# Decoder block on eight cores: residual on VectorE, norm row spread later, channel sums in one product, wide first picks, more warm-up

## The chip, the cores and the metric

The kernel runs on the 8 cores of one Trainium2 chip. Each core works alone on 64 of the 512 tokens and nothing is exchanged between them. The metric is the device time of the slowest core, in microseconds (us). The kernel before takes 338.14 us (median of three runs, 337.68 to 339.6).

## What is computed

One layer of a decoder, with a PEER feed-forward part. With D = 1024:

```
h = RMSNorm(x)
q, k, v, g, u_val, u_gate, gate_A, gate_B = split(h @ w_in)
A = (swish(g) * GroupNorm(retention(rot(q), rot(k), v))) @ w_ret
B = swish(LayerNorm(causal_conv31(u_val * sigmoid(u_gate)))) @ w_conv + b
x = x + (sigmoid(gate_A) * A + sigmoid(gate_B) * B) @ w_out
hn = RMSNorm(x)
scores = (hn @ w_query) . sub_keys          # 8 heads, two lists of 128 keys each
16 best experts of 128 x 128 per token and head, from the 16 best of each list
x = x + sum over the experts of gelu(hn . u[e]) * gate * v[e]
out = RMSNorm(x)
```

The rows u[e] and v[e] lie side by side in one table in HBM, so that an expert is one row of 8 KB. A core fetches 64 tokens x 128 experts = 8192 such rows, 67 MB, which is by far the most that it moves; its weights, keys and inputs are 39.5 MB.

## The kernel before

Every engine has its program written out by hand, and semaphores join them. TensorE's order is fixed by a list of jobs (`JOBS`); each job gets one of eight PSUM banks in turn, and `start(job)` waits until the engine that read the bank's last content has freed it. `done(engine, job)` waits for TensorE's job.

The first part, the mixers. SP issues all weight loads in one queue: 34 loads of 1 MB (`load(i)`) into ten and then fourteen slots. A load waits until the job that read the slot last is done (`LOAD_AFTER`), and all later loads stand behind it. TensorE starts with matmuls on zeros (`warm`, `WARM = (4, 6)`: four ahead of the first transposes of x, six behind them), then the products Q, UV, the transposes XT of the earlier tokens, CS, UG, K, GR, GA, the retention scores SC and G, the channel means CM, RO, GB with the channel variances CV and the transposes YT inside it, PA, PB, MT (transposes of the mixed rows), WO (product with w_out). The means over 512 channels are products with `mean512`, a 128 x 128 tile filled with 1/512 (`channel_sum`, L523): the four blocks of channels are summed in PSUM by four matmuls of 64 columns each. The residual x is added by TensorE: four matmuls with the identity open WO's banks (L570), and WO's product adds to them. `spread_param(0)` (L521) is a thin product that copies the row of weights of the second norm to all partitions; ScalarE moves it to SBUF (`param_out(0)`), and VectorE reads it when it makes `hn` at L1038. ScalarE and VectorE then split `hn` in two parts (`hsplit`), for the products that spread it over the experts.

The second part, the experts, in four stages of two heads (s = 0 to 3) with two halves of eight experts each (`sub`). TensorE makes the queries QT, their transposes QX and scores PS. VectorE finds the eight best of each list (`rank_first`), of their sums, and the numbers of the eight experts (`pick(s, 0)`): for each rank k one instruction at L1116 compares `iota` with the position of rank k, multiplies with the candidate's number and sums over the 20 candidates. One product TI transposes the numbers (`across`), VectorE casts them to `idx` (`take_experts`), and GpSimd starts a gather for each of 64 tiles g (128 rows, 1 MB, L845). There are eight slots for gathered rows, so gather g + 8 waits until TensorE has used tile g. For each tile TensorE spreads `hn` over the rows (BC, `spread_rows`, L631), VectorE multiplies and sums (`dot`, L1164), ScalarE applies Gelu (L787), VectorE writes the weights (`weigh`), and TensorE adds the tile's v rows to the result (V, `add_rows`, L640). The first index list of eight tiles comes from `pick(0, 0)`; the tiles come from HBM in their order, and the last two are fetched in halves (L855). Stage 0 stands in line as: VectorE rank_first, pick(0, 0), take_experts(0), rank_second, pick(0, 1), gates(0), then the dots; TensorE match(0), query(1), across(0), match(1), spread_rows(0) and (1), the product that opens the result's bank (L657), query(2), across(1), query(2, 1), gates_across(0), match(2).

Every matmul here is fp32, and the profile counts two instructions for each.

Of the kernel before, what the change touches and what calls it, by code (L numbers as in the profile page):

```python
# [18 lines left out]
P = 128  # L19
# [10 lines left out]
CH = 4  # L30
# [61 lines left out]
Z_SLOTS = 8  # L92
WARM = (4, 6)
SINGLES = 4
# [6 lines left out]
JOBS += [("GB", 0), ("CV", 0), ("GB", 1), ("GB", 2), ("YT", 0), ("GB", 3)]  # L101
JOBS += [("PA", 0), ("PA", 1), ("PB", 0), ("PB", 1), ("MT", 0), ("RW", 0), ("MT", 1), ("WO", 0), ("WO", 1)]
JOBS += [("HT", 0), ("HT", 1), ("QT0", 0), ("MS", 0), ("QT0", 1), ("QX", 0), ("PS", 0)]
JOBS += [("QT1", 0), ("QT1", 1), ("TI", 0), ("QX", 1), ("PS", 1), ("BC", 0), ("BC", 1)]
JOBS += [("QT2", 0), ("TI", 1), ("QT2", 1), ("TG", 0), ("QX", 2), ("PS", 2)]

# [57 lines left out]
def build(nc, xw, weights, table, keys, consts, params, rowp, rope, out):  # L164
# [3 lines left out]
    def at(name, shape, kb, dt=F32):  # L168
        return nc.alloc_sbuf_tensor_at(name, shape, dt, offset=base + int(kb * KB))
# [51 lines left out]
    prm = more("prm", [P, N_PARAM])  # L221
    picked = at("picked", [P, TOPK, NCAND], top[0], BF16)
    val = more("val", [P, CH, CW])
    sg = more("sg", [P, CH, CW])
# [32 lines left out]
    pair = more("pair", [P, 2, T])  # L257
    rrow = more("rrow", [P, P])
    small = more("small", [P, 48])
    rd = more("rd", [P, WT, H])  # L260
# [35 lines left out]
    def sem(name):  # L296
        return ctx.enter_context(nc.semaphore(name))
# [22 lines left out]
    idx_done, dot_done, weigh_done, rstf_done, fin_done, eps_done = (sem(n) for n in ("idx_done", "dot_done", "weigh_done", "rstf_done", "fin_done", "eps_done"))  # L320

    rw_done, cs_done, rd_done, cmask_done = (sem(n) for n in ("rw_done", "cs_done", "rd_done", "cmask_done"))
    krot_done, sel_done, zero_done, pair_done = (sem(n) for n in ("krot_done", "sel_done", "zero_done", "pair_done"))
# [19 lines left out]
    def _(sp):  # L343
# [12 lines left out]
        load(1)  # L356
        sp.dma_start(cst[:, P:], consts).then_inc(cst_in, 16)
        load(2)
        sp.dma_start(thin_rope[:, :], rope).then_inc(rope_in, 16)
        for tt in range(WT - 1):  # L360
            load_x(tt)
        for i in range(3, 6):
            load(i)
# [14 lines left out]
    def _(pe):  # L378
# [144 lines left out]
        def channel_sum(job, src):  # L523
            b = start((job, 0))
            for ch in range(CH):
                mm = pe.matmul(b[:, 0:T], mean512[:, :], src[:, ch, :], start=(ch == 0), stop=(ch == CH - 1))
            end(mm)

# [36 lines left out]

        for piece in range(2):
            b = start(("WO", piece))
            for half in range(2):
                cols = half * HD + piece * 2 * P
                pe.matmul(b[half * T:(half + 1) * T, 0:2 * P], ident[:, T:], xr[:, WT - 1, cols:cols + 2 * P], start=True, stop=False)  # L570
        spread_param(0)
        pe.wait_ge(mix_done, 2)
# [6 lines left out]
        for piece in range(2):  # L579
            project_piece("WO", mixed, DC, 2, piece, fresh=False)  # L580

# [67 lines left out]
        query(1, 1)  # L649
        across(0)  # L650
        match(1)
        pe.wait_ge(sel_done, 2 * TOKS)
        pe.wait_ge(lo_done, 1)
        pe.wait_ge(zero_done, 1)
        spread_rows(0)
        spread_rows(1)
        pe.matmul(psum[:, ACC, :], ident, x1[:, :], start=True, stop=False)  # L657
        query(2, 0)
        across(1)
        query(2, 1)  # L660
# [25 lines left out]
    def _(act):  # L686
# [17 lines left out]
        act.wait_ge(r2_done, 1)  # L704
        act.activation(rst3, r2[:, WT - 1:WT], ACT.Sqrt).then_inc(rt3_done, 1)
        for tt in range(WT - 1):
            act.wait_ge(sq_done, tt + 1)
            squares(tt)
# [34 lines left out]
        for part in range(2):  # L743
            copy_out(("MT", part), mixT[:, 2 * part:2 * part + 2, :, :].rearrange("p j h n -> p (j h n)"), n=2 * P).then_inc(mixT_done, 1)
            free(("MT", part), mixT_done, part + 1)
        param_out(0)
        def mean_root(i, dst, signal):
# [9 lines left out]
        mean_root(0, rst1, rt1_done)  # L757
        act.wait_ge(hn_done, 1)
        act.activation(hsplit[:, 0, :], hn[:, :], ACT.Copy).then_inc(hi_done, 1)

# [4 lines left out]
        def scores_out(s):  # L765

            if s >= 2:
                done(act, ("QX", s - 2))
            done(act, (f"QT{s}", 1))
            act.wait_ge(rst1_done, 1)  # L770
            act.activation(wide(qrow[:, s % 2, :, :]), bank((f"QT{s}", 0))[:, 0:2 * P], ACT.Copy, scale=rst1).then_inc(qrow_done, 1)
            free((f"QT{s}", 0), qrow_done, s + 1)
            copy_out(("QX", s), wide(qT[:, s, :, :]), n=2 * P).then_inc(qT_done, 1)
            free(("QX", s), qT_done, s + 1)
            if s:
                copy_out(("PS", s), wide(sc[:, s, :, :]), n=2 * NKEY).then_inc(sc_done, 1)
                free(("PS", s), sc_done, s)

        for s in range(STAGES - 1):
            if s == 2:  # L780
                exp(0)
            scores_out(s)
        for k, batch in enumerate(BATCHES):
# [75 lines left out]
    def _(dve):  # L859
# [119 lines left out]
        dve.wait_ge(conv_done, TAPS * CH)  # L979
        dve.tensor_tensor(cc[:, :, :], cacc[:, :, :], bc(bank(("CM", 0))[:, 0:T], 1, CH), ALU.subtract).then_inc(cc_done, 1)  # L980
        free(("CM", 0), cc_done, 1)

# [9 lines left out]
        done(dve, ("CV", 0))  # L992
        dve.tensor_scalar(csd[:, :], bank(("CV", 0))[:, 0:T], LN_EPS, None, ALU.add).then_inc(cvar_done, 1)
        free(("CV", 0), cvar_done, 1)
        dve.wait_ge(gs_done, 1)
# [20 lines left out]
        for part, cols in enumerate(pieces):  # L1016
# [3 lines left out]
            dve.tensor_tensor(mix[:, cols], mixa[:, cols], mixb[:, cols], ALU.add).then_inc(mix_done, 1)  # L1020

        for part, cols in enumerate(pieces):
            done(dve, ("WO", part))
            dve.tensor_copy(x1[:, cols], bank(("WO", part))[:, 0:2 * P]).then_inc(x1_done, 1)
            free(("WO", part), x1_done, part + 1)
# [10 lines left out]
        dve.wait_ge(rst1_done, 1)  # L1036
        dve.wait_ge(rw_done, 1)
        dve.scalar_tensor_tensor(hn[:, :], x1[:, :], rst1, RP("g_ffn"), ALU.mult, ALU.mult).then_inc(hn_done, 1)  # L1038
        dve.wait_ge(hi_done, 1)
        dve.tensor_tensor(hsplit[:, 1, :], hn[:, :], hsplit[:, 0, :].bitcast(F32), ALU.subtract).then_inc(lo_done, 1)  # L1040

# [70 lines left out]
        def pick(s, sub):  # L1112

            n = (CAND_8, NCAND)[sub]
            for k in range(sub * RANKS, (sub + 1) * RANKS):
                n_k = step(dve.scalar_tensor_tensor(picked[:, k, 0:n], C("iota")[:, 0:n], pf[:, s, k:k + 1], cande[:, s, 0:n], ALU.is_equal, ALU.mult,  # L1116
                                                    accum_out=expert[:, s, k:k + 1]))
            dve.wait_ge(dve_step, n_k)
            dve.tensor_tensor(spread[:, s, 0, sub, :, :], bc(expert[:, s, sub * RANKS:(sub + 1) * RANKS], 1, 2 * TOKS), mask, ALU.mult).then_inc(spread_done, 1)
# [33 lines left out]
        take_experts(0)  # L1153
        rank_second(0)
        pick(0, 1)
        gates(0)

# [155 lines left out]
```

## Time and profile before

| | before |
|---|---|
| median of three runs | 338.14 us |
| profiled execution | 338.56 us |
| span of its slowest core (core 3) | 336.7 us |
| spans of the eight cores | 330.8 to 336.7 us |
| busy on core 3: PE, DVE, ACT, POOL | 80%, 55%, 16%, 22% of the span |
| moved by core 3 | 106.89 MB, 317 GB/s over the span |
| chain that ended last: PE, DMA, DVE | 44%, 42%, 7% of the span |

The page of the profile cuts the span in 40 slices of 8.4 us and writes each engine's busy share in tenths:

```profile
PE   8799999999999869579795796768766586577564
DVE  2205599981321385688557874896543444344352
PEclk9879999999999987977989789778589877985987
DMA  6999999999999939999999999999999999999970
GB/s 200 294 356 337 344 344 343 338 347 327 342 330 335 342 106 297 308 339 337 344 341 335 341 340 347 338 313 345 326 345 348 333 335 351 345 341 340 314 280 34
```

PE is TensorE, DVE VectorE, ACT ScalarE, POOL GpSimd. PEclk is the clock granted to TensorE in tenths of the full 2.4 GHz; DMA is the mean busy share of the core's 16 DMA engines. TensorE has little idle time in the first fourteen slices, VectorE is busy in parts, and the DMA row is at nine in all slices but the first, one in the middle and the last. The profiled execution's time is 1.86 us more than the span of its slowest core.

### The profile page before, as it was taken

What the parts mean: (1) busy time and instruction counts of PE and PEld (TensorE: products, weight loads), DVE (VectorE), ACT (ScalarE), POOL (GpSimd) and SP (SyncE); (2) the same over time, 40 slices, a digit from 0 to 9 for tenths busy, and PEclk for the clock granted to TensorE, in tenths of its full rate; (3) what the DMA queues carried; (4) which work ended last, traced back from release to release, by engine and by line L of the source; (5) the groups of instructions that cost most, each with busy time, mean ns of one, the idle gap of its engine ahead of it and who ended that gap; (6) DMA issues with size and microseconds to landing.
All of it is one profiled execution on the core that took longest, in us unless ns stands there. A gap on an engine that the chain in (4) does not pass through costs nothing.

```text
span 336.7 us, 4647 instructions; the slowest of 8 cores (330.8 to 336.7 us)
## 1 busy us (share of the span) xinstructions
PE 270.1 (80%) x1618; PEld 130.0 (39%) x1618; DVE 184.1 (55%) x719; ACT 55.6 (16%) x112; POOL 74.8 (22%) x98
## 2 busy tenths in 40 slices
PE   8799999999999869579795796768766586577564
PEld 6798644788345445212332231222211221122110
DVE  2205599981321385688557874896543444344352
ACT  4033004023501412230004000120000000000003
POOL 2000036000030035222422244224224233242200
PEclk9879999999999987977989789778589877985987
DMA  6999999999999939999999999999999999999970
GB/s 200 294 356 337 344 344 343 338 347 327 342 330 335 342 106 297 308 339 337 344 341 335 341 340 347 338 313 345 326 345 348 333 335 351 345 341 340 314 280 34
DMA packets 16066, 106.89 MB, mean 317 GB/s; under 512 B 1798, under 2 KB 2310, under 8 KB 3756
## 3 DMA queue, kind: packets, MB, share of 16 engines
q0 software_dynamic: 9504, 67.11, 58.8%
q1 hardware_dynamic: 6252, 39.10, 34.4%
q10 hardware_dynamic: 288, 0.39, 0.3%
q8 instruction: 13, 0.21, 0.2%
q14 instruction: 9, 0.07, 0.1%
HBM read 106.33 MB, written 0.26 MB: 317 GB/s over the span
## 4 chain that ended last, share of the span: by engine, by line
PE 44%; DMA 42%; DVE 7%; issue 2%; ACT 2%; POOL 1%; SPq 0%; DVEq 0%; POOLq 0%; ACTq 0%
DMA rows<-table,idx 33%; PE psum L419 10%; PE psum L640 6%; PE psum L407 5%; DMA rows<-table,last_idx 5%; PE psum L515 4%; PE psum L489 4%; DVE rows L1164 4%; DMA wslot<-weights 4%; PE psum L434 3%; PE psum L631 3%; POOL rows L845 1%; PE psum L542 1%; PE psum L504 1%; PE psum L621 1%
## 5 line engine op out<-in xcount | busy, mean ns | idle before, releaser
L1164 DVE SCALAR_TENSOR_TENSOR rows<-rows,psum 128x1024 f32<-128x1024 f32 x64 | 78.1, 1221 | 60.0 <-DMA rows<-table,idx 54.9
L631 PE MATMUL psum<-hsplit,sel 64*128 64x512 f32 x256 | 53.8, 510 | 49.3 <-DVEq L873 49.3
L845 POOL DMA_INDIRECT rows<-table,idx x62 | 58.2, 939 | 148.4 <-PE psum L640 115.2
L640 PE MATMUL psum<-rows,wide_w 128*32 128x512 f32 x512 | 84.4, 790 | 3.3 <-DMA rows<-table,last_idx 2.1
L631 PEld LDWEIGHTS psum<-hsplit,sel 64*128 64x128 f32 x256 | 22.7, 214 | 93.1 <-DVEq L873 86.1
L640 PEld LDWEIGHTS psum<-rows,wide_w 128*32 128x32 f32 x512 | 15.9, 131 | 48.7 <-issue 34.0
L787 ACT ACTIVATE ge<-dots 128x2 f32<-128x2 f32 (+1 forms) x34 | 6.9, 204 | 156.6 <-DVE rows L1164 152.2
L943 DVE SCALAR_TENSOR_TENSOR cacc<-cpad,prm,cacc 128x64 f32<-128x64 f32 x120 | 30.2, 327 | 0.1
L407 PE MATMUL psum<-xT,wslot 128*128 128x96 f32 (+1 forms) x160 | 21.8, 305 | 2.2 <-DMA wslot<-weights 2.2
L407 PEld LDWEIGHTS psum<-xT,wslot 128*128 128x128 f32 x160 | 21.4, 220 | 3.6 <-DMA wslot<-weights 1.9
L419 PE MATMUL psum<-wslot,hT 128*64 128x512 f32 (+1 forms) x96 | 18.0, 524 | 0.0
L1177 DVE TENSOR_TENSOR wide_w<-ge,gm 128x16 f32<-128x16 f32 (+1 forms) x34 | 6.4, 187 | 17.6 <-ACT ge L787 16.9
L828 POOL TENSOR_TENSOR ktmp<-kraw,cs 128x512 f32<-128x512 f32 x4 | 5.3, 1350 | 46.2 <-ACT kraw L689 46.2
L419 PE MATMUL psum<-wslot,hnT 128*64 128x256 f32 x128 | 15.5, 389 | 0.1
L515 PE MATMUL psum<-scm,xr 128*128 128x256 f32 x64 | 14.0, 379 | 0.0
L489 PE MATMUL psum<-xT,wslot 128*128 128x512 f32 x32 | 13.9, 593 | 0.0
L515 PEld LDWEIGHTS psum<-scm,xr 128*128 128x128 f32 x64 | 12.2, 190 | 1.7
L1116 DVE SCALAR_TENSOR_TENSOR picked<-cst,pf,cande 128x20 bf16<-128x20 f32 (+1 forms) x64 | 12.3, 255 | 0.0
L419 PEld LDWEIGHTS psum<-wslot,hnT 128*64 128x64 f32 x128 | 9.3, 140 | 6.7 <-issue 2.9
L838 POOL CAST sel<-pair 128x64 fp32r<-128x64 f32 x16 | 2.9, 235 | 36.9 <-issue 36.9
L419 PEld LDWEIGHTS psum<-wslot,hT 128*64 128x64 f32 x96 | 6.7, 137 | 9.0 <-issue 7.7
L489 PEld LDWEIGHTS psum<-xT,wslot 128*128 128x128 f32 x32 | 6.0, 190 | 7.2 <-issue 7.2
(179 smaller groups left out, 226.3 us busy)
## 6 DMA issues: line engine op xcount, KB each, us to landing
wslot<-weights SPq DMA_DIRECT2D x33, 1024.0 KB, 19.2
xr<-xw SPq DMA_DIRECT2D x3, 512.0 KB, 16.4
wslot<-weights SPq DMA_DIRECT2D x2, 512.0 KB, 7.6
keyT<-keys SPq DMA_DIRECT2D x1, 1024.0 KB, 9.4
rows<-table,idx POOLq DMA_INDIRECT x62, 17.7
xr<-xw SPq DMA_DIRECT2D x1, 256.0 KB, 3.1
xr<-xw ACTq DMA_DIRECT2D x1, 256.0 KB, 3.3
cst<-consts SPq DMA_DIRECT2D x1, 173.0 KB, 12.5
```

Source lines behind the costliest of these rows:

```text
L407: mm = pe.matmul(b[:, t * n:(t + 1) * n], w[:, c, :], rhs[:, c, :], start=(c == 0), stop=(c == DC - 1))
L419: mm = pe.matmul(b[half * T:(half + 1) * T, 0:n], lhs(c), w[:, q, half * n:(half + 1) * n], start=(c == 0), stop=(c == chunks - 1))
L434: mm = pe.matmul(b[half * T:(half + 1) * T, 0:2 * P], lhs(c), w[:, half * HD + piece * 2 * P:half * HD + (piece + 1) * 2 * P], start=(fres ...
L489: mm = pe.matmul(b, w[:, c, :], xT[:, c, :], start=(c == 0), stop=(c == DC - 1))
L515: mm = pe.matmul(b[:, j * H * T:(j + 1) * H * T], xr[:, mt, c * P:(c + 1) * P], scm[:, mt, :], start=(mt == 0), stop=(mt == WT - 1))
L631: mm = pe.matmul(psum[:, BANK["BC", g][half], :], sel[tok, g % NT, :], hsplit[tok, part, :], start=(part == 0), stop=(part == 1))
L640: mm = pe.matmul(psum[q * 32:(q + 1) * 32, ACC, :], wide_w[:, g % Z_SLOTS, th, NT - 1 - n:NT - 1 - n + T // 2], rows[:, slot, 1, half * HD ...
L787: act.activation(ge[:, batch.start:batch.stop], dots[:, batch.start:batch.stop], ACT.Gelu).then_inc(gelu_done, 1)
L845: pool.indirect_dma_start(rows[:, g % G_SLOTS, :, :].rearrange("p a d -> p (a d)"), None, table, bass.IndirectOffsetOnAxis(idx[:, g // SNT ...
L943: ins = dve.scalar_tensor_tensor(cacc[:, ch, :], src, PR("dww", ch * TAPS + k), cacc[:, ch, :], ALU.mult, ALU.add)
L1116: n_k = step(dve.scalar_tensor_tensor(picked[:, k, 0:n], C("iota")[:, 0:n], pf[:, s, k:k + 1], cande[:, s, 0:n], ALU.is_equal, ALU.mult, a ...
L1164: dve.scalar_tensor_tensor(u, u, 1.0, psum[:, b:b + 2, :].rearrange("p b d -> p (b d)"), ALU.mult, ALU.mult, accum_out=dots[:, g:g + 1]).t ...
```

## The change

Seven edits, in both halves of the kernel:

- `WARM` goes from (4, 6) to (4, 9): three more matmuls on zeros ahead of Q.
- The load of the constants goes in SP's queue from behind weight load 1 to behind the three loads of x.
- `channel_sum` becomes one matmul of 256 columns, and VectorE sums the four blocks of 64 with a `tensor_reduce` from PSUM (both for CM and for CV) into `csum`.
- The residual: ScalarE copies the core's own rows of x into `x1` early (two copies behind the first square root); the four identity matmuls of WO are gone, and VectorE adds WO's banks to `x1` where it copied them.
- `spread_param(0)` goes from between MT(0) and MT(1) to behind `across(0)`, and ScalarE's `param_out(0)` with it into the output of stage 1; `hn` and `hsplit` are made behind `rank_second(0)` and around `pick(0, 1)`.
- `pick(0, 0)` is done by three wide instructions (compare, multiply, reduce over 8 x 20 elements) in place of eight.
- TensorE's order behind match(1): first the product of L657, query(2, 0) and across(1), then spread_rows(0) and (1).

```diff
...
 Z_SLOTS = 8
-WARM = (4, 6)
+WARM = (4, 9)
 SINGLES = 4
...
 JOBS += [("GB", 0), ("CV", 0), ("GB", 1), ("GB", 2), ("YT", 0), ("GB", 3)]
-JOBS += [("PA", 0), ("PA", 1), ("PB", 0), ("PB", 1), ("MT", 0), ("RW", 0), ("MT", 1), ("WO", 0), ("WO", 1)]
+JOBS += [("PA", 0), ("PA", 1), ("PB", 0), ("PB", 1), ("MT", 0), ("MT", 1), ("WO", 0), ("WO", 1)]
 JOBS += [("HT", 0), ("HT", 1), ("QT0", 0), ("MS", 0), ("QT0", 1), ("QX", 0), ("PS", 0)]
-JOBS += [("QT1", 0), ("QT1", 1), ("TI", 0), ("QX", 1), ("PS", 1), ("BC", 0), ("BC", 1)]
-JOBS += [("QT2", 0), ("TI", 1), ("QT2", 1), ("TG", 0), ("QX", 2), ("PS", 2)]
+JOBS += [("QT1", 0), ("QT1", 1), ("TI", 0), ("RW", 0), ("QX", 1), ("PS", 1)]
+JOBS += [("QT2", 0), ("TI", 1), ("BC", 0), ("BC", 1), ("QT2", 1), ("TG", 0), ("QX", 2), ("PS", 2)]
...
     picked = at("picked", [P, TOPK, NCAND], top[0], BF16)
+    equal = at("equal", [P, RANKS, CAND_8], top[0])
     val = more("val", [P, CH, CW])
...
     rrow = more("rrow", [P, P])
+    csum = rrow[:, 0:T]
     small = more("small", [P, 48])
...
+    own_done = sem("own_done")
     rw_done, cs_done, rd_done, cmask_done = (sem(n) for n in ("rw_done", "cs_done", "rd_done", "cmask_done"))
...
         load(1)
-        sp.dma_start(cst[:, P:], consts).then_inc(cst_in, 16)
         load(2)
...
             load_x(tt)
+        sp.dma_start(cst[:, P:], consts).then_inc(cst_in, 16)
         for i in range(3, 6):
...
             b = start((job, 0))
-            for ch in range(CH):
-                mm = pe.matmul(b[:, 0:T], mean512[:, :], src[:, ch, :], start=(ch == 0), stop=(ch == CH - 1))
-            end(mm)
+            end(pe.matmul(b[:, 0:2 * P], mean512[:, :], wide(src[:, :, :]), start=True, stop=True))
...
-        for piece in range(2):
-            b = start(("WO", piece))
-            for half in range(2):
-                cols = half * HD + piece * 2 * P
-                pe.matmul(b[half * T:(half + 1) * T, 0:2 * P], ident[:, T:], xr[:, WT - 1, cols:cols + 2 * P], start=True, stop=False)
-        spread_param(0)
         pe.wait_ge(mix_done, 2)
...
         for piece in range(2):
-            project_piece("WO", mixed, DC, 2, piece, fresh=False)
+            project_piece("WO", mixed, DC, 2, piece)
...
         across(0)
+        spread_param(0)
         match(1)
+        pe.matmul(psum[:, ACC, :], ident, x1[:, :], start=True, stop=False)
+        query(2, 0)
+        across(1)
         pe.wait_ge(sel_done, 2 * TOKS)
...
         spread_rows(1)
-        pe.matmul(psum[:, ACC, :], ident, x1[:, :], start=True, stop=False)
-        query(2, 0)
-        across(1)
         query(2, 1)
...
         act.activation(rst3, r2[:, WT - 1:WT], ACT.Sqrt).then_inc(rt3_done, 1)
+        for half in range(2):
+            act.activation(x1[half * T:(half + 1) * T, :], xr[T:, WT - 1, half * HD:(half + 1) * HD], ACT.Copy).then_inc(own_done, 1)
         for tt in range(WT - 1):
...
             free(("MT", part), mixT_done, part + 1)
-        param_out(0)
         def mean_root(i, dst, signal):
...
         mean_root(0, rst1, rt1_done)
-        act.wait_ge(hn_done, 1)
-        act.activation(hsplit[:, 0, :], hn[:, :], ACT.Copy).then_inc(hi_done, 1)
...
             free((f"QT{s}", 0), qrow_done, s + 1)
+            if s == 1:
+                param_out(0)
             copy_out(("QX", s), wide(qT[:, s, :, :]), n=2 * P).then_inc(qT_done, 1)
...
                 exp(0)
+                act.wait_ge(hn_done, 1)
+                act.activation(hsplit[:, 0, :], hn[:, :], ACT.Copy).then_inc(hi_done, 1)
             scores_out(s)
...
         dve.wait_ge(conv_done, TAPS * CH)
-        dve.tensor_tensor(cc[:, :, :], cacc[:, :, :], bc(bank(("CM", 0))[:, 0:T], 1, CH), ALU.subtract).then_inc(cc_done, 1)
-        free(("CM", 0), cc_done, 1)
+        n = step(dve.tensor_reduce(csum, bank(("CM", 0))[:, 0:2 * P].rearrange("p (c t) -> p t c", c=CH), AX.X, ALU.add))
+        free(("CM", 0), dve_step, n)
+        dve.tensor_tensor(cc[:, :, :], cacc[:, :, :], bc(csum, 1, CH), ALU.subtract).then_inc(cc_done, 1)
...
         done(dve, ("CV", 0))
-        dve.tensor_scalar(csd[:, :], bank(("CV", 0))[:, 0:T], LN_EPS, None, ALU.add).then_inc(cvar_done, 1)
-        free(("CV", 0), cvar_done, 1)
+        dve.wait_ge(cc_done, 1)
+        n = step(dve.tensor_reduce(csum, bank(("CV", 0))[:, 0:2 * P].rearrange("p (c t) -> p t c", c=CH), AX.X, ALU.add))
+        free(("CV", 0), dve_step, n)
+        dve.tensor_scalar(csd[:, :], csum, LN_EPS, None, ALU.add).then_inc(cvar_done, 1)
         dve.wait_ge(gs_done, 1)
...
+        dve.wait_ge(own_done, 2)
         for part, cols in enumerate(pieces):
             done(dve, ("WO", part))
-            dve.tensor_copy(x1[:, cols], bank(("WO", part))[:, 0:2 * P]).then_inc(x1_done, 1)
+            dve.tensor_tensor(x1[:, cols], x1[:, cols], bank(("WO", part))[:, 0:2 * P], ALU.add).then_inc(x1_done, 1)
             free(("WO", part), x1_done, part + 1)
...
         dve.wait_ge(rst1_done, 1)
-        dve.wait_ge(rw_done, 1)
-        dve.scalar_tensor_tensor(hn[:, :], x1[:, :], rst1, RP("g_ffn"), ALU.mult, ALU.mult).then_inc(hn_done, 1)
-        dve.wait_ge(hi_done, 1)
-        dve.tensor_tensor(hsplit[:, 1, :], hn[:, :], hsplit[:, 0, :].bitcast(F32), ALU.subtract).then_inc(lo_done, 1)
...
+            if (s, sub) == (0, 0):
+                after(dve.tensor_tensor(equal[:, :, :], bc(C("iota")[:, 0:CAND_8], 1, RANKS), bc(pf[:, 0, 0:RANKS], 2, CAND_8), ALU.is_equal))
+                after(dve.tensor_tensor(equal[:, :, :], equal[:, :, :], bc(cande[:, 0, 0:CAND_8], 1, RANKS), ALU.mult))
+                after(dve.tensor_reduce(expert[:, 0, 0:RANKS], equal[:, :, :], AX.X, ALU.add))
+                dve.tensor_tensor(spread[:, s, 0, sub, :, :], bc(expert[:, s, sub * RANKS:(sub + 1) * RANKS], 1, 2 * TOKS), mask, ALU.mult).then_inc(spread_done, 1)
+                return
             n = (CAND_8, NCAND)[sub]
...
         rank_second(0)
+        dve.wait_ge(rw_done, 1)
+        dve.scalar_tensor_tensor(hn[:, :], x1[:, :], rst1, RP("g_ffn"), ALU.mult, ALU.mult).then_inc(hn_done, 1)
         pick(0, 1)
+        dve.wait_ge(hi_done, 1)
+        dve.tensor_tensor(hsplit[:, 1, :], hn[:, :], hsplit[:, 0, :].bitcast(F32), ALU.subtract).then_inc(lo_done, 1)
         gates(0)
...
```

## Rows read from the trace of the kernel before

**Rows 1.** Spans and mean granted clock of three cores.

```profile
core 3: 336.7 us, clock 0.876
core 4: 333.7 us, clock 0.839
...
core 7: 331.2 us, clock 0.892
```

**Rows 2.** Chain ended last, core 3: start, duration, work.

```profile
14.55 10.61 PE psum L407 x64
...
29.70 7.32 PE psum L407 x64
...
78.71 0.84 PE psum L526 x8
...
79.69 3.71 PE psum L542 x64
...
85.12 1.04 PE psum L526 x8
...
100.78 1.01 PE psum L570 x8
101.79 1.05 PE psum L521 x2
...
120.27 1.38 DVE picked L1116 x16
```

**Rows 3.** Windows: busy PE, PEld, DVE, ACT, POOL, clock, DMA share, GB/s, core 3.

```profile
20.00:119.00 99.00, 97.43 (x614) 63.04 (x615) 52.09 (x186) 26.41 (x45) 10.90 (x22) 0.99 0.99 340
119.00:128.00 9.00, 6.34 (x43) 3.97 (x38) 7.86 (x72) 2.74 (x5) 3.96 (x5) 0.76 0.32 110
```

**Rows 4.** The same windows of core 7.

```profile
119.00:128.00 9.00, 6.66 (x36) 3.46 (x38) 5.93 (x50) 2.46 (x5) 5.93 (x7) 0.81 0.78 297
```

**Rows 5.** Gathers of cores 3, 7 and 4: min/median/max ns, first and last start.

```profile
L845 POOL DMA_INDIRECT rows<-table,idx x62: 932/936/1134, 123.0 to 302.4; - x62
...
L845 POOL DMA_INDIRECT rows<-table,idx x62: 932/936/1134, 120.4 to 297.1; - x62
...
L845 POOL DMA_INDIRECT rows<-table,idx x62: 932/937/1134, 121.7 to 303.9; - x62
```

**Rows 6.** Timeline of core 3, start: start, duration, work, [idle before <-releaser].

```profile
5.44 2.76 PE L459 MATMUL psum<-hs 128*128 128x256 f32 x12
...
8.70 3.85 PE L407 MATMUL psum<-xT,wslot 128*128 128x64 f32 x32 [0.51 <-DMA wslot<-weights]
...
14.55 1.81 PE L407 MATMUL psum<-xT,wslot 128*128 128x96 f32 x7 [1.73 <-DMA wslot<-weights]
```

**Rows 7.** Timelines of cores 0 and 6, the same stretch.

```profile
14.23 2.02 PE L407 MATMUL psum<-xT,wslot 128*128 128x96 f32 x16 [1.08 <-DMA wslot<-weights]
...
10.21 4.62 PE L407 MATMUL psum<-xT,wslot 128*128 128x64 f32 x32 [1.14 <-DMA wslot<-weights]
```

**Rows 8.** Windows of core 3: the clock behind the gap, and the gather phase.

```profile
16.00:18.00 2.00, 2.00 (x11) 2.00 (x11) 0.00 (x0) 0.00 (x0) 0.00 (x0) 0.50 1.02 335
...
140.00:320.00 180.00, 130.11 (x768) 40.66 (x764) 107.54 (x414) 15.99 (x42) 54.27 (x58) 0.82 0.99 338
```

**Rows 9.** Timeline of core 3: what stands around the edited steps.

```profile
78.75 0.84 ACT L725 ACTIVATE hs<-psum,prm 128x256 f32<-128x256 f32 x2 [2.62 <-PE psum L515]
...
87.71 0.42 DVE L1001 TENSOR_TENSOR yrow<-on,gs 128x256 f32<-128x256 f32 x1
...
101.03 0.42 DVE L1020 TENSOR_TENSOR mix<-mixa,mixb 128x256 f32<-128x256 f32 x1
...
114.16 0.75 DVE L1038 SCALAR_TENSOR_TENSOR hn<-x,small,rwp 128x512 f32<-128x512 f32 x1
...
121.67 0.29 DVE L1119 TENSOR_TENSOR spread<-expert,cst 128x128 f32<-128x128 f32 x1
...
140.90 0.94 POOL L845 DMA_INDIRECT rows<-table,idx  x1 [8.36 <-PE psum L640]
```

## The prediction, made before the changed kernel was run

> **What bounds the kernel now.** I read the spans of the cores first, then the chain that ended last, the windows by stage, and the timelines around each edited line. The slowest core is core 3 with 336.7 us; core 7 needs 331.2 us [rows 1]. In the chain the reader sees two halves. Up to the first index list it is TensorE almost without a gap; from there on it is the gathers. The windows show a second thing beside that chain: from 20 to 119 us the DMA engines are 0.99 busy at 340 GB/s, from 140 to 320 us again 0.99 at 338 GB/s, but from 119 to 128 us only 0.32 [rows 3, 8]. So on core 3 the weights have all come at about 119.5 us, the first gather is issued at 123.0 us [rows 5], and in the stretch of 9 us the DMA engines idle for 9 x (1 - 0.32) = 6.1 us. Core 7 issues its first gather at 120.4 us and idles 9 x (1 - 0.78) = 2.0 us [rows 4, 5]. Whatever moves the first gather forward is worth one for one while this hole is open, and nothing once it is shut: both streams of bytes run at the same 340 GB/s and neither gets smaller. Span less first gather is 213.7 us on core 3, 212.0 on core 4, 210.8 on core 7 [rows 1, 5], so the start of the gathers explains most of the difference between cores.
>
> **Why core 3 is late.** The 64 instructions of UV take 10.61 us in its chain, the 64 alike of UG 7.32 us [rows 2]. The granted clock is 0.50 from 16 to 18 us [rows 8], the 1.2 GHz level; before, TensorE sat idle 0.51 us ahead of Q and 1.73 us ahead of UV, both times for weights [rows 6]. On core 6 one gap of 1.14 us ahead of Q came before Q's 32 instructions took 4.62 us, where core 3 took 3.85; on core 0 a gap of 1.08 us led to no slow stretch [rows 6, 7]. The half clock costs core 3 10.61 - 7.32 = 3.3 us.
>
> **The change part by part, on core 3.**
> *Warm-up.* Twelve instructions took 2.76 us, 0.23 each [rows 6]; six more are 1.38 us. They would end at 8.20 + 1.38 = 9.58, so Q starts 0.88 us later than at 8.70, and the work ahead of UV ends near 13.7 in place of 14.55 - 1.73 = 12.82. The second gap shrinks to about 0.85 us, below the 1.08 that did no harm on core 0. I take the whole 3.3 us back; the other end is nothing. The price falls on a core that had no gap, which can lose the full 1.38 us; I take core 7, with the earliest gather of the three, for one.
> *Constants behind x.* 173 KB at 340 GB/s is 0.5 us by which weight load 2 and x come earlier. It counts where UV's second half waits for load 2 or the transposes for x. The constants' first reader, VectorE at L928, stands behind UG's end at 29.70 + 7.32 = 37.0; x has landed before UG begins at 29.7 [rows 2], so the constants are there by 30.2 or so. GpSimd's sel copies, the other reader, come behind PA. Weight loads 3 and on keep their place in the queue. Nothing for core 3, up to 0.5 elsewhere.
> *Channel sums.* Eight instructions take 0.84 and 1.04 us [rows 2]; two of 256 columns should take 2 x 0.23 = 0.46, by the warm-up's own row [rows 6]. At CM this is free: RO starts at 79.69 only because it waits for ScalarE's last copies, 78.75 + 0.84 = 79.59 [rows 2, 9]. At CV it saves 0.6 us of TensorE. VectorE gets two reductions of 256 elements from PSUM, for which its add over 256 elements, 0.42 us, is the nearest row [rows 9]; both ends 0.3 and 0.6. The first moves the squares by nothing that TensorE waits for (CV stands 5 us later); the second is covered by CV's earlier end, and yrow is ready at 88.13 [rows 9], 1 us ahead of the transposes that then come at 89.1. If that cover went, each 0.1 us more would cost 0.1.
> *Residual and norm row.* L570 and L521 take 1.01 + 1.05 = 2.06 us between MT(0) and MT(1) [rows 2]. MT(1) also waits for VectorE's mix, ready at 101.03 + 0.42 = 101.45 [rows 9]. So MT(1) comes at 101.5 and not at 102.84: 1.3 us are won, the rest is a new wait for mix, which is what comes last then. The add on VectorE has the same 256 columns as the copy it replaces: 0, within 0.1. ScalarE's two copies of x lie ahead of squares whose x is still on its way: 0; uncovered they would be two copies of 512 columns, about 1.2 us by the 0.84 for two of 256 [rows 9]. The norm row's 1.05 us reappear behind across(0), where QX(1) before waited for VectorE to free the bank of PS(0) at L1090, its first step behind the index list; in the new order QX(1) gets another bank. The path to the first index list has passed, and nothing of SP or GpSimd stands behind it.
> *First picks.* The eight take 1.38 us [rows 2]. Three dependent instructions over 160 elements: the row over 128 elements is 0.29, the one over 256 is 0.42 [rows 9], so 0.33 each, plus some 0.04 between, 1.10 us. Gain 0.3 us, between 0.1 and 0.6, straight on the path to the first gather.
> *hn, hsplit, the order behind match(1).* VectorE has two passes over 512 columns, about 0.75 us each [rows 9], more between the index list and the first dot. spread_rows(0) comes two products later. Both delay the first dots by up to 1 us, hence also the ninth gather, which waits for the first tile's V. It was issued at 140.90 [rows 9], while eight gathers of 1.05 MB at 340 GB/s, 3.1 us each, keep the DMA engines busy until 123 + 25 = 148 at least. Cover 7 us: 0. If it went, each us of delay would be a us of the end.
> Sum up to the first gather: clock 3.3 less 0.3 for what the late Q does not give back, CV 0.6, MT 1.3, picks 0.3: 5.2 us, from 123.0 to 117.8.
>
> **What the end makes of it.** The weights end near 119.5 whatever TensorE does, so the hole is shut, but for the ends of both streams: I leave 1.0 us idle (0.5 to 2). Core 3: 336.7 - (6.1 - 1.0) = 331.6. Core 7: 1.4 lost at the start, 2.2 won behind it, first gather 0.8 earlier: 331.2 - 0.8 = 330.4. Core 4 gains the 2.2 alone: 333.7 - 2.2 = 331.5. The slowest core has then some 331.6. The profiled execution took 1.86 us beside its span (338.56 - 336.7): 333.4. The median of the runs shown is 0.4 below the profiled one: 333.0 us.
>
> **Rivals.**
> *The clock still falls on some core.* In this profile a gap of 1.08 us did no harm and one of 1.14 us did [rows 7], and loads do not land alike in each execution; with eight cores one is enough. Such a core keeps the 2.2 us and loses 3.3: its gather starts near 120.8, the hole keeps some 3.6 of its 6.1 us, the span is 336.7 - 2.5 = 334.2 and the time 335.7 us. For it: the two gaps lie close together. Against: the longer warm-up shuts the gap ahead of Q wholly.
> The Trainium skill (TensorE: Matmul & The Clock Gate, What's actually happening) says that the gate's view of activity runs freely, and that the same kernel therefore warms up at another place in each run. By that rule this rival would hold in many executions. Here cores 3 and 6 fell and core 0 did not, at gaps much alike, which agrees.
> *More than the hole.* If the weight stream also ends earlier, since slots come free earlier, the span loses up to 1.3 us more: 331.7 us. Against: 0.99 busy already [rows 3].
> *The start moves and the end does not.* If the gather stream, once it overlaps with the last weights, is later slowed by other cores doing the same, half of the gain is lost: 336.7 - 1.5 = 335.2 and 336.7 us in time. 338 GB/s over 180 us at 0.99 [rows 8] speaks against a limit outside the core.
> *Slower: TensorE at half clock in the gather phase.* From 140 to 320 us the mean granted clock is 0.82 and PE busy 130 of 180 us [rows 8]. If the order behind match(1) and the early start left it at the 1.2 GHz level throughout, work of 130 x 0.82 = 107 us at full clock would take 213 us, 33 more than the gathers' 180, net of the 5 won +28 us. The change turns slower once that work takes over 185 us, that is below a mean clock of 107 / 185 = 0.58. A quarter of the way from there to half clock, 8 us behind the forecast, gives some 341 us. Nothing in the change touches the load per tile, so I give it little.
>
> **How the numbers follow.** Forecast, hole shut (333.0 us): 0.60. Clock falls on a core (335.7): 0.18. More (331.7): 0.10. End keeps half (336.7): 0.08. Slower (341): 0.04. A measurement of this kernel tells about 0.5%, 1.7 us, from no change: faster is below 336.4 us. All of the first and third, and most of the second (0.15) lie there, with a few hundredths of the fourth: 0.88. Same 0.08, slower 0.04. The range takes the bounds of the residual idle time and of the picks at its low end, 331.3, and the second case with its spread at the high end, 336.0.
>
> **What would show it.** Windows from 16 to 20 us at full clock on all cores; CV and CM as two instructions of some 0.2 us; MT(1) behind a wait for VectorE's mix; three instructions in place of L1116's first eight; the first gather near 118 to 120 us on all cores; a DMA share above 0.85 from 119 to 128 us; span less first gather longer than now on core 3's like, since the hole is gone. A first gather at 118 with an unchanged end, a clock of 0.50 before 20 us, or DMA idle time behind 130 us would make it wrong.

## Result and profile after

The changed kernel takes 337.33 us (median of 20 runs) against 339.74 us for the kernel before, run beside it 20 times. The ratio is 0.9933 with a 95% interval of 0.9917 to 0.9950: faster by 0.67%, 2.3 us. (In some executions the cores of one die show a lower clock and the time is some per cent longer; the ratios and the table of the experiments leave these out.) I had forecast 338.14 to 333.0, which is 1.5% or 5.1 us. The direction held, the size was a bit less than half of it, and the measured time lies above my range, which ended at 336.0. Part of that last miss is the level: the kernel before itself measured 1.6 us more over 20 runs than over the three that I had. The ratio applied to 338.14 gives 335.9 us, just inside the range; the size of the gain is less than half of the forecast at either level.

The page after, the rows that answer to the five of the section on the time before:

```profile
PE   8899999999999888857595797577786668658663
DVE  2205499991411285788556874688444344444363
PEclk9879999999999988599979787977858977798599
DMA  6999999999999989999999999999999999999981
GB/s 171 277 343 329 333 341 332 330 339 332 333 329 338 327 280 322 331 333 338 335 332 339 327 335 336 346 321 332 339 331 325 347 335 334 344 338 340 317 288 39
```

The one slice of the DMA row that stood at 3, with 106 GB/s, stands at 8 now, with 280 GB/s: the hole between the weights and the gathers is nearly shut. But slices 3 to 14, the weights, read 334 GB/s on average where they read 340 before. Spans of four of the eight cores (they run from 332.0 to 335.8, where they ran from 330.8 to 336.7):

```profile
core 0: 334.3 us, clock 0.878
...
core 2: 335.8 us, clock 0.893
...
core 4: 332.0 us, clock 0.895
core 5: 335.0 us, clock 0.883
```

The chain of core 2, the slowest (start, duration, work), answers to [rows 2]:

```profile
15.22 10.50 PE psum L410 x64
...
30.25 7.32 PE psum L410 x64
...
79.27 0.43 PE psum L528 x2
79.70 0.54 issue
80.24 3.71 PE psum L543 x64
...
85.67 0.63 PE psum L528 x2
...
98.68 1.90 PE psum L437 x16
...
101.18 0.44 DVE mix L1022
101.66 0.44 PE psum L445 x2
102.09 7.08 PE psum L437 x64
...
119.22 0.34 DVE equal L1114
119.59 0.34 DVE equal L1115
119.95 0.33 DVE expert L1116
```

Two rows of the chain of core 3 in the kernel before, the last product of PB and WO's:

```profile
98.53 1.88 PE psum L434 x16
...
103.21 7.08 PE psum L434 x64
```

Every local edit shows. CM takes 0.43 us in place of 0.84, and RO waits 0.54 us behind it, as it waited for the same copies of ScalarE before: nothing won there. CV takes 0.63 in place of 1.04: 0.4 us won. L570 and L521 are gone from between MT(0) and MT(1), and MT(1) waits for VectorE's mix: WO's product starts 102.09 - 98.68 = 3.41 us behind the start of PB's last product, and it was 103.21 - 98.53 = 4.68 before: 1.3 us won. The wide picks take 119.22 to 120.28 and 1.1 us in place of 1.4: 0.3 us. But UV still takes 10.50 us on this core. The timeline of core 2 on VectorE and GpSimd answers to [rows 9]:

```profile
79.73 0.43 DVE L979 TENSOR_REDUCE rrow<-psum 128x64 f32<-128x256 f32 x1 [4.63 <-PE psum L528]
...
86.34 0.42 DVE L994 TENSOR_REDUCE rrow<-psum 128x64 f32<-128x256 f32 x1 [1.43 <-PE psum L528]
...
88.10 0.42 DVE L1003 TENSOR_TENSOR yrow<-on,gs 128x256 f32<-128x256 f32 x1
...
141.34 0.94 POOL L844 DMA_INDIRECT rows<-table,idx  x1 [9.53 <-PE psum L635]
```

The reductions take 0.42 us each, as the row of the add had said, and yrow is ready at 88.52, 1.3 us ahead of its transposes. The ninth gather goes out at 141.34, when the first eight (8 x 3.1 us from 121.6) still have some 5 us to run.

The first gathers of cores 2, 4 and 5 (min/median/max ns, first and last start):

```profile
L844 POOL DMA_INDIRECT rows<-table,idx x62: 935/939/1288, 121.6 to 305.2; - x62
```

```profile
L844 POOL DMA_INDIRECT rows<-table,idx x62: 932/936/1290, 117.9 to 300.4; - x62
```

```profile
L844 POOL DMA_INDIRECT rows<-table,idx x62: 932/937/1466, 120.3 to 303.5; - x62
```

And the windows of core 2 and then of core 4 (columns as in [rows 3]):

```profile
16.00:18.00 2.00, 2.00 (x11) 2.00 (x11) 0.35 (x1) 0.00 (x0) 0.00 (x0) 0.50 0.88 277
20.00:119.00 99.00, 96.30 (x606) 62.37 (x606) 52.37 (x195) 25.20 (x43) 10.94 (x22) 0.99 1.00 335
119.00:128.00 9.00, 7.42 (x38) 3.40 (x36) 7.84 (x54) 3.89 (x7) 5.19 (x5) 0.81 0.87 279
140.00:320.00 180.00, 126.50 (x756) 39.67 (x748) 106.47 (x407) 15.77 (x41) 54.51 (x58) 0.84 0.99 335
```

```profile
119.00:128.00 9.00, 8.26 (x42) 4.32 (x44) 7.41 (x49) 2.88 (x6) 6.87 (x8) 0.64 1.02 362
```

The hole is 9 x (1 - 0.87) = 1.2 us on core 2 and nothing on core 4, against 6.1 on the slowest core before [rows 3]. The clock is at the 1.2 GHz level from 16 to 18 us on core 2 as it was on core 3 [rows 8]. On cores 0 and 5 the clock fell in a new place. Their chains (core 0, then core 5):

```profile
8.28 19.43 DMA wslot<-weights
...
27.84 10.42 PE psum L410 x64
```

```profile
7.57 19.55 DMA wslot<-weights
...
27.25 8.98 PE psum L410 x64
```

These are UG's 64 instructions, 7.36 us on core 4. They wait for weight load 3, and behind that wait a part of them runs at the lower clock. No UG of the kernel before had such a gap in its profile; six of the eight have one here, of 0.29 to 0.93 us. The experiments below tell where it comes from.

### The profile page after: what moved, and what is told of

It is laid out like the page before. It is cut to its first block, busy times and chain, and to the rows that moved or that the text cites. A ratio compares the mean times of both kernels' runs of the same rounds, so it can differ in the third digit from the quotient of the medians.

```text
span 335.8 us, 4612 instructions; the slowest of 8 cores (332.0 to 335.8 us)
## 1 busy us (share of the span) xinstructions
PE 265.4 (79%) x1604; PEld 128.3 (38%) x1604; DVE 184.1 (55%) x708; ACT 56.7 (17%) x114; POOL 75.5 (22%) x98
## 4 chain that ended last, share of the span: by engine, by line
PE 43%; DMA 38%; DVE 12%; issue 3%; ACT 2%; POOL 1%; SPq 0%; DVEq 0%; ACTq 0%
DMA rows<-table,idx 34%; PE psum L422 10%; PE psum L635 6%; DVE rows L1173 6%; PE psum L410 5%; PE psum L518 4%; PE psum L492 4%; DMA wslot<-weights 4%; PE psum L437 3%; PE psum L626 2%; PE psum L543 1%; PE psum L507 1%; PE psum L616 1%; DVE picked L1121 1%; POOL rows L844 1%
## 5 line engine op out<-in xcount | busy, mean ns | idle before, releaser
L626 PE MATMUL psum<-hsplit,sel 64*128 64x512 f32 x256 | 51.2, 487 | 54.1 <-DVEq L872 51.8
L635 PE MATMUL psum<-rows,wide_w 128*32 128x512 f32 x512 | 82.1, 769 | 1.4 <-DVE wide_w L1186 0.7
L626 PEld LDWEIGHTS psum<-hsplit,sel 64*128 64x128 f32 x256 | 21.8, 207 | 98.1 <-DVEq L872 85.0
L1121 DVE SCALAR_TENSOR_TENSOR picked<-cst,pf,cande 128x54 bf16<-128x54 f32 (+1 forms) x56 | 10.7, 256 | 0.0
```

What stands on the lines that cost most here:

```text
L626: mm = pe.matmul(psum[:, BANK["BC", g][half], :], sel[tok, g % NT, :], hsplit[tok, part, :], start=(part == 0), stop=(part == 1))
L635: mm = pe.matmul(psum[q * 32:(q + 1) * 32, ACC, :], wide_w[:, g % Z_SLOTS, th, NT - 1 - n:NT - 1 - n + T // 2], rows[:, slot, 1, half * HD ...
```

## Experiments

Three groups of kernels, each group on one chip with the kernel before beside it. The level differs between groups by more than the effect (before: 343.4, 336.5 and 335.8 us), so only ratios are compared across them. The time is a median; the last two columns average, over the executions of a kernel, the mean and the longest of the eight spans.

| group, kernel | time | ratio to before, 95% interval | mean span | longest span |
|---|---|---|---|---|
| 1 before, beside | 343.38 | 1 | 338.3 | 341.6 |
| 1 before_again | 343.13 | 1.000 (0.997 to 1.003) | 338.4 | 341.6 |
| 1 after_again | 341.29 | 0.9934 (0.9902 to 0.9965) | 336.6 | 339.5 |
| 1 warm_only | 342.45 | 0.9972 (0.9948 to 0.9996) | 338.1 | 340.5 |
| 1 no_warm | 341.55 | 0.9960 (0.9933 to 0.9988) | 337.1 | 340.2 |
| 2 before, beside | 336.53 | 1 | 332.3 | 334.6 |
| 2 half_k | 335.59 | 0.9968 (0.9941 to 0.9994) | 331.5 | 334.0 |
| 2 residual_back | 335.07 | 0.9967 (0.9939 to 0.9995) | 331.3 | 333.4 |
| 2 cst_later | 333.50 | 0.9908 (0.9883 to 0.9933) | 330.2 | 331.9 |
| 2 warm_ug | 333.80 | 0.9918 (0.9892 to 0.9943) | 330.9 | 332.3 |
| 3 before, beside | 335.82 | 1 | 331.4 | 333.8 |
| 3 half_wo | 332.27 | 0.9908 (0.9883 to 0.9934) | 328.9 | 330.1 |
| 3 late_wo | 335.94 | 1.0019 (1.0001 to 1.0037) | 332.2 | 334.4 |
| 3 after_third | 333.26 | 0.9926 (0.9903 to 0.9949) | 329.5 | 331.5 |
| 3 cst_again | 332.94 | 0.9921 (0.9896 to 0.9946) | 329.3 | 331.2 |

**before_again and after_again: is the lower rate the change's doing?** Both kernels as they are.

> The kernel before, profiled on the same chip as the three runs beside it. Theory A (the streams of bytes bound both kernels, and the lower rate in the profile of after, 334 in place of 340 GB/s from 20 to 119 us, is this chip's or that execution's and not the change's): ratio 1.000, and its DMA rate from 20 to 119 us is within 1.5 GB/s of that of after_again. Theory B (the change itself lowers the rate, since cores that used to idle for some us now all pull at once): its rate stays near 340 while after_again shows 334.

> The changed kernel. Both theories: ratio 0.990 to 0.996. Theory A: rate from 20 to 119 us as in before_again; DMA share from 119 to 128 us above 0.85 on all cores, against 0.25 to 0.8 there. Theory B: rate 5 GB/s below before_again.

The rate from 20 to 119 us, mean of eight cores, is 335.4 GB/s in before_again and 333.6 in after_again; from 140 to 320 us it is 334.0 and 333.9. In the two kernels of group 3 that issue the same transfers, late_wo with a hole and after_third without, it is 339.8 and 339.5. The 1.8 GB/s between the first two are a little more than the 1.5 that theory A allowed, and far from the 5 of theory B; group 3 shows 0.3. The rate belongs to the chip or the session: theory A. In this group the hole was not shut (shares down to 0.49 at 119 to 128 us in after_again, where above 0.85 was expected), since TensorE lost time in stretches of a mean clock of 0.81. They came on cores 0 to 3 at once, from about 55 to 70 us, in both kernels, and on the other four in pairs; the profile of before_again has a second one on cores 0 to 3, from 95 to 110 us, which after_again lacks. So these two profiles must not be compared core by core. A window of core 1 of before_again, and the same one of core 0:

```profile
60.00:65.00 5.00, 5.00 (x20) 4.24 (x20) 2.94 (x12) 0.46 (x1) 0.00 (x0) 0.81 0.96 329
```

```profile
60.00:65.00 5.00, 5.00 (x21) 4.24 (x20) 2.95 (x13) 0.00 (x0) 0.00 (x0) 0.81 1.00 349
```

**warm_only and no_warm: what is the warm-up worth?**

```diff
-WARM = (4, 6)
+WARM = (4, 9)
```

in the kernel before, and the reverse in the changed one.

> The kernel before with the longer warm-up alone. If the slow stretch of the clock in the first 20 us is what makes the slowest core late: fewer slow cores, 0.995 (1.5 to 2 us). If the slow stretch only moves to the next wait for weights (ahead of UG): within 0.2% of before.

> The changed kernel with the old warm-up. If the warm-up brings a good part of the gain: 0.997 or above. If the hole is shut by the other edits anyway: the same 0.993 as the whole change.

Alone it brings 0.28%, about 0.9 us, and taking it out costs 0.9960 - 0.9934 = 0.26%, again 0.9 us. Both lie between the two outcomes that were expected. The first interval just leaves out 1; the second difference is smaller than its own uncertainty. But both pairs say the same: some two fifths of the gain, and far from the 3.3 us that I had counted. The other six edits bring 0.40%, 1.4 us.

The profiles show what it does. With the long warm-up alone no UV runs slow (one UG does, 8.98 us); in before_again two UV do, and in no_warm three UV (9.1 to 9.8 us) and one UG. They also show where the gap at UG comes from. In warm_only it is at most 0.24 us. In no_warm, with the old warm-up, it is 0.47 to 0.77 us on four cores. So it comes with the other edits, and cst_later below points to the place of the constants.

**half_k: TensorE early, first try.** The kernel leaves out half of K's sum over D.

```diff
-            for c in range(DC):
-                mm = pe.matmul(b, w[:, c, :], xT[:, c, :], start=(c == 0), stop=(c == DC - 1))
+            for c in range(HC):
+                mm = pe.matmul(b, w[:, c, :], xT[:, c, :], start=(c == 0), stop=(c == HC - 1))
```

> The changed kernel without half of K's sum over D (16 of 32 instructions of L492), so that TensorE comes some 6.9 us earlier to the first index list; all transfers stay. Floor theory (once the weights' and the gathers' streams join, the end is bytes over rate plus a fixed tail): first gather near 112 to 116 us, no idle DMA time from 119 to 128 us on any core, all spans within 1.5 us of each other near 333.3 us, and the time only 0.3 to 0.7% below the changed kernel, that is ratio 0.987 to 0.991. Chain theory (the first gather still moves the end one for one): 6.9 us or 2% below the changed kernel, ratio 0.973.

Both theories missed: the first gather came at 117.3 to 122.2 us, no earlier than in the changed kernel. The chain of its core 3 shows who took TensorE's place:

```profile
46.90 12.64 DVE cacc L942 x65
...
60.23 0.35 DVE scm L971
...
60.71 15.74 PE psum L518 x64
```

VectorE's convolution stands ahead of the masked scores (scm) in its order, and TensorE sits idle 3.54 us for those; it waits for weights in GA as well (0.88 and 1.08 us), and from 60 to 65 us its mean clock is 0.68. So in the middle of the mixers VectorE stands close behind TensorE, and more speed of TensorE there brought nothing. The run says nothing on the floor.

**half_wo and late_wo: the same question behind all those places.** The first leaves out half of WO's sum over D, the second adds eight matmuls on zeros ahead of MT(0).

```diff
-            pe.wait_ge(mixT_done, c // HC + 1)
+            pe.wait_ge(mixT_done, 2)
...
-            project_piece("WO", mixed, DC, 2, piece)
+            project_piece("WO", mixed, HC, 2, piece)
```

```diff
+        warm(8)
         pe.wait_ge(mix_done, 1)
```

> The changed kernel without half of WO's sum over D (32 of 64 instructions), so that TensorE comes about 3.5 us earlier to the first index list, behind all places where the other engines or the weights could hold it up; all transfers stay. Floor theory (with the hole shut, the end is bytes over rate): first gather 114 to 116 us, hole 0 on all cores, and against after_third only what single late cores still had: mean span lower by 0.3 to 1.0 us, slowest core by 0.5 to 1.5. Chain theory: all spans 3.5 us lower.

> The changed kernel with eight matmuls on zeros' place (3.7 us, their result unused) ahead of MT(0), of which the wait for mix behind it absorbs 1. First gather about 2.7 us later. Floor theory: the hole grows by 2 to 2.7 us, so mean and slowest span grow by about as much, and together with half_wo the curve has its kink at the changed kernel's own first gather. Chain theory: 2.7 us slower, as half_wo is 3.5 faster.

> The changed kernel once more, as the reference for this chip: ratio 0.991 to 0.996; mean over the cores of the first gather 2.0 to 3 us earlier than the kernel before has, one to three cores with a slow UV or UG (over 8 us).

The first gather, mean of eight cores in the profiles, is at 114.9 us in half_wo, 117.8 in after_third and 121.5 in late_wo. Rows of the gathers of core 1 of half_wo, and of core 5 of late_wo, the latest:

```profile
L844 POOL DMA_INDIRECT rows<-table,idx x62: 932/936/1134, 114.4 to 298.4; - x62
```

```profile
L845 POOL DMA_INDIRECT rows<-table,idx x62: 932/937/1134, 122.9 to 302.1; - x62
```

Their windows from 119 to 128 us, in the same order:

```profile
119.00:128.00 9.00, 4.73 (x28) 2.62 (x26) 4.42 (x24) 0.62 (x1) 3.92 (x5) 0.83 1.00 334
```

```profile
119.00:128.00 9.00, 7.43 (x54) 4.15 (x50) 7.79 (x57) 3.88 (x7) 4.04 (x5) 1.00 0.39 117
```

2.9 us earlier is worth 0.5 us of the mean span and 1.3 of the longest; 3.7 us later costs 2.8 and 3.0. (2.7 us later was expected; three cores of late_wo's profile also came late to Q or ran UG slow, and the mean of the other five is 120.5.) The curve bends at the changed kernel's own first gather, as the floor theory said, and chain theory falls. What half_wo still wins is on single late cores. Even it, with no hole on any core, has spans from 327.8 to 330.0 in its profile, so the slowest of eight stays about 1 to 1.5 us above the mean for reasons outside the hole.

**residual_back: the residual's share.** The four matmuls of L570 and spread_param(0) with its copy go back to where they were, the rest stays.

```diff
+        for piece in range(2):
+            b = start(("WO", piece))
+            for half in range(2):
+                cols = half * HD + piece * 2 * P
+                pe.matmul(b[half * T:(half + 1) * T, 0:2 * P], ident[:, T:], xr[:, WT - 1, cols:cols + 2 * P], start=True, stop=False)
+        spread_param(0)
...
-            dve.tensor_tensor(x1[:, cols], x1[:, cols], bank(("WO", part))[:, 0:2 * P], ALU.add).then_inc(x1_done, 1)
+            dve.tensor_copy(x1[:, cols], bank(("WO", part))[:, 0:2 * P]).then_inc(x1_done, 1)
```

> The changed kernel with the residual on TensorE again and the norm's row spread between MT(0) and MT(1) as before. The step as predicted: WO's product starts 1.3 us later behind PB, the first gather 1.3 us later. Hole open on the slowest core: ratio 0.996 to 0.998 in place of 0.993. Hole shut there: no difference from the changed kernel.

0.9967, mean first gather at 119.1 us, 1.3 later than after_third of the other group. That fits half of the gain for this edit, but the changed kernel was not in this group, and the intervals of 0.9967 and 0.9933 overlap. Within the group there is cst_later, which differs from the changed kernel only in the place of the constants: its mean span is 330.2 against 331.3 us, more than the scatter of the executions. So the edit is worth some 1.2 us of the mean span, unless the constants have a share in it, for which cst_again shows nothing that can be told.

**cst_later, warm_ug, cst_again: can the gap at UG be shut?** The first moves the constants behind weight load 4:

```diff
-        sp.dma_start(cst[:, P:], consts).then_inc(cst_in, 16)
-        for i in range(3, 6):
+        for i in range(3, 5):
             load(i)
+        sp.dma_start(cst[:, P:], consts).then_inc(cst_in, 16)
+        load(5)
```

The second has that and a `warm(2)` ahead of UG; the third is the first again.

> The changed kernel with the constants behind weight load 4, so that loads 3 and 4, for which UG waits 0.3 to 1.2 us, land 0.5 us earlier. If the waits ahead of UG let the clock fall and make a core late: gaps ahead of UG below 0.7 us, fewer UG of over 8 us, ratio 0.990 to 0.993. If not: the same as the changed kernel.

> As cst_later, and two matmuls on zeros (0.92 us) ahead of UG, where TensorE would idle. If the clock falling at UG is what keeps the slowest core late: all eight UG at 7.4 us, ratio 0.988 to 0.992. If the slowest core is late for another reason (the stretches of 0.81 mean clock, the rate of the transfers): within 0.2% of the changed kernel.

> The changed kernel with the constants behind weight load 4, once more beside the changed kernel on one chip. If the waits ahead of UG still cost: ratio to before 0.1 to 0.3% below that of after_third. If the earlier 0.9908 was chance: equal within 0.1%.

In the 24 cores of these three profiles no UG runs slow and one UV does (9.0 us), and in cst_later and cst_again no core has a gap ahead of UG. The seven profiles with the long warm-up and the constants ahead of weight load 3 (after, after_again, after_third, half_k, half_wo, late_wo, residual_back) have nine slow UG on 56 cores, 8.98 us or more: two in after, three in after_again, two each in half_k and late_wo, none in the other three. So the gap at UG comes from the place of the constants, and moving them behind weight load 4 shuts it. Still, beside the changed kernel on one chip the difference is 0.9921 against 0.9926, nothing that can be told. In that group after_third had no fallen clock at all, where one to three cores had been expected, so its profile had nothing to mend. No version that computes the whole layer beats the changed kernel beyond doubt.

## Why the prediction was right in direction and wrong in size

*What bounds the kernel.* Right in the mechanism: the hole is what an earlier first gather is worth. Within one profile a core's span rises by 0.98 us, give or take 0.2, per us of its own hole, here the idle DMA time from 118 to 132 us (a fit over the 112 cores of fourteen profiles, with a level of its own for each profile and a term for the hole of the core's neighbour). Both streams of bytes set the rest. The rival in which the gathers are slowed later and half of the gain is lost names a time near the measured one, but not the cause: from 140 to 320 us the rates of before_again and after_again are 334.0 and 333.9 GB/s.

*Channel sums.* CM free, as predicted. CV 0.4 us in place of 0.6: its two instructions take 0.63 us and not the 0.46 that I had from a mean of twelve in a row. CM's two take 0.43 in the same chain, so why CV's take longer is open.

*Residual, norm row.* Right: 1.3 us, and the new wait is VectorE's mix.

*First picks.* Right: 0.3 us.

*hn, hsplit, order.* Right in that it costs nothing to be seen; the cover was some 5 us on core 2, not the 7 I had given.

*Constants.* Right that the path of TensorE loses nothing to them up to UG, but blind to what followed: weight load 3 keeps its place, load 2 and x come earlier, and TensorE now waits ahead of UG, where in two of the three profiles of the changed kernel two and three cores lost their clock.

*Warm-up.* This is the step that failed. I wrote "I take the whole 3.3 us back". The two pairs of kernels give 0.9 us. First, the 3.3 us are there only on a core whose clock fell. My one profile had three such cores, the slowest among them; before_again has two, and the time is that of the slowest core in many executions. Second, the clock still falls: of the changed kernel's eight cores in its profile one lost it in UV and two in UG. A clock of 0.50 before 20 us, which I had named as a sign of being wrong, is there on core 2, and the first gathers of cores 2 and 0 came at 121.6 and 122.3 us, outside my 118 to 120. My rival of the falling clock had the fact, at 0.18, but looked for it ahead of Q and UV, not ahead of UG. Without the warm-up's term the sum would have been 2.2 us, close to what was measured, but partly by luck: the six other edits brought 1.4 us in place of 2.2, and the warm-up 0.9.

*What the end makes of it.* By the fit, a span without a hole is 329.6 us in the profile before. My forecast went from 7.1 us above this level (336.7) to 2.0 above it (331.6): 5.1 us. Over many executions the longest span does this:

- Group 3, level 329.9 in after_third: 3.9 us above it before, 1.6 after, so 2.3 us.
- Group 1, level 334.1 in both: 7.5 us above it before, 5.4 after, so 2.1 us.
- The runs of the result, level 333.6: 335.5 - 333.6 = 1.9 us above it after. With the measured 2.3 us that makes some 4.2 before; the spans of these runs of the kernel before are not on record.

So in group 3 and in the result the end was as forecast and the start was too high: the 6.1 us of hole of one profiled execution were taken for what the slowest core has usually. In group 1 the start was as in my profile and the end missed, since the stretches of 0.81 keep TensorE late and the hole open. A level comes from one profile each, and those of group 3 run from 328.5 to 329.9, so each distance is good to about 1 us only; the differences do not depend on it. The three runs that I was shown were as long as my profile, so its core 3 was no outlier there; why that session's spread differed is open.

*Level.* The rate of 340 GB/s was one session's; the changed kernel's profile has 334. By the means of the eight cores in both parts (340.4 and 336.8 before, 334.1 and 333.5 after) 39.8 and 67.1 MB take 320.3 us in place of 316.2. It lifted the time over my range, though the kernel before rose by 1.6 us only. That it rose by less than 4 fits a smaller hole: at a lower rate the weights end later, for the same TensorE. Mean first gather less mean hole is 121.7 - 3.9 = 117.8 us in the profile before and 117.7 in late_wo, both at 340 GB/s, and 124.9 - 4.8 = 120.1 in before_again at 335. By this estimate some 2 of the 6.1 us were not there to be won at 334 GB/s. No run changes the rate alone, and group 3, at 340 GB/s, won no more.

## What to carry to other kernels

When a transfer stream is the bound and the compute chain only opens a hole in it, sum the gain up to the hole's size on a usual slowest core, not on the one in the profile: look at all eight cores, and take out what a fallen clock added to some. When an edit lets TensorE come earlier, follow it to the next load in the queue, since a new gap can open there, and the clock can fall behind it. A small transfer moved in the queue does the same to the loads around it. And before counting on speed in a stage, read how far the other engines' orders (here the convolution ahead of the masked scores) stand behind.

## What was not expected of the hardware

The same transfers ran at 340 and 337 GB/s in one session and at 334 and 334 in another, 0.99 to 1.00 busy in both, and that alone is worth 4 us. While some cores stood in the hole, others went well above these rates: in the profile of the kernel before, core 7 moved 430 GB/s while core 6 moved 53 (window of core 7, then of core 6).

```profile
124.00:126.00 2.00, 2.00 (x6) 0.50 (x2) 1.76 (x18) 0.79 (x2) 1.46 (x3) 0.50 1.02 430
```

```profile
124.00:126.00 2.00, 1.93 (x17) 1.34 (x18) 1.86 (x20) 1.14 (x2) 1.69 (x2) 1.00 0.29 53
```

So 340 GB/s at a busy share of 0.99 is no limit of the core alone; something shared holds it there. The prediction had read the same share as an argument against a limit outside the core. Yet in the fit the hole of a core's neighbour (0 and 1, 2 and 3, ...) changes its span by -0.07 us per us, give or take 0.2, which is nothing that can be told. The first bytes did not follow the first gather at a fixed distance either: in the profile before, core 7 issued it at 120.4 us and its data flowed from 122.0, core 3 at 123.0 and from about 125.7. The late core lost a further us there, for a reason that is open. A gap of 1.15 us ahead of UV brought the clock down on core 2 after, one of 1.13 us ahead of Q on core 5 did not; ahead of UG the same gap of 0.73 us left core 1 at 7.36 us and brought core 5 to 8.98. The gap's length alone does not tell. And in the middle of the mixers, in the first group, cores 0 to 3 ran at a mean clock of 0.81 for about 15 us at once and the other four in pairs for 5 to 15, in both kernels. The profile that I started from had this only from about 104 us on and on two cores (4 and 5), and after_third not at all from 20 to 114 us.
